# LayerNorm of the second layer's sixteen tiles on VectorE alone, in half tiles of 512 columns

**Trace summary.** One profiled execution on the slowest core, in us unless ns is written; L12 is line 12 of the kernel. 1 busy time (PEld: TensorE's weight loads), 2 busy tenths in 40 slices (PEclk: granted clock), 3 DMA queues, 4 the chain that ended last, 5 costly groups with the idle time before them and its releaser, 6 DMA issues.

```text
span 1281.2 us, 29082 instructions; the slowest of 8 cores (1273.0 to 1281.2 us)
## 1 busy us (share of the span) xinstructions
PE 1158.3 (90%) x9188; PEld 654.3 (51%) x9320; DVE 837.1 (65%) x1488; ACT 726.9 (57%) x1231; POOL 665.0 (52%) x520
## 2 busy tenths in 40 slices
PE   0279999999999999999769999999999999979995
PEld 0136665666666666566535455644444444434442
DVE  0137777777777777777726666257676676775775
ACT  1255766777766677777524556366666666641222
POOL 1015767777776777777745657012222212124787
PEclk9979999999999999999979999999999999999998
DMA  8924444333342222232182662031321103020453
GB/s 179 243 70 67 68 68 67 57 52 51 50 63 34 35 34 35 35 51 34 26 169 77 183 189 99 17 67 34 57 43 35 35 2 79 6 83 32 150 158 122
DMA packets 21604, 94.66 MB, mean 74 GB/s; under 512 B 3280, under 2 KB 3536, under 8 KB 17744
## 3 DMA queue, kind: packets, MB, share of 16 engines
q0 software_dynamic: 9792, 47.32, 23.7%
q1 hardware_dynamic: 11664, 45.48, 10.7%
HBM read 123.33 MB, written 16.78 MB: 109 GB/s over the span
## 4 chain that ended last, share of the span: by engine, by line
PE 77%; DMA 8%; POOL 4%; issue 4%; DVE 3%; ACT 3%; DVEq 0%; ACTq 0%; SPq 0%; POOLq 0%
PE pair L696 11%; PE bank L723 9%; PE pair L518 9%; PE bank L764 8%; PE pair L544 8%; PE pair L505 8%; PE pair L529 8%; DMA sb_oT<-ada_w 3%; PE pair L781 3%; DMA sb_arena<-x 3%; PE pair L794 2%; PE bank L557 2%; DMA sb_arena<-hg_w_out 1%; PE bank L599 1%; PE bank L804 1%
## 5 line engine op out<-in xcount | busy, mean ns | idle before, releaser
L696 PE MATMUL pair<-sb_arena,sb_oT 128*128 128x512 bf16 x1001 | 228.4, 387 | 5.2 <-DMA sb_arena<-hg_w_out 3.7
L356 POOL TENSOR_TENSOR sb_arena<-sb_arena,sb_den 128x512 f32<-128x512 f32 x64 | 66.7, 1042 | 279.5 <-DVE sb_den L1298 279.5
L696 PEld LDWEIGHTS pair<-sb_arena,sb_oT 128*128 128x128 bf16 x1024 | 101.7, 99 | 126.6 <-issue 13.3
L201 POOL TENSOR_TENSOR sb_arena<-sb_arena 128x512 f32<-128x512 f32 x64 | 68.1, 1064 | 147.3 <-DVE sb_arena L1123 142.5
L1276 DVE TENSOR_TENSOR sb_arena<-sb_arena 128x1024 bf16<-128x1024 bf16 x124 | 91.9, 741 | 71.1 <-ACT sb_arena L1047 70.8
L1047 ACT ACTIVATE sb_arena<-pair 128x1024 bf16<-128x1024 f32 x124 | 126.5, 1020 | 20.2 <-PE pair L781 17.3
L341 POOL TENSOR_TENSOR sb_arena<-sb_arena 128x1024 f32<-128x1024 f32 x32 | 84.0, 2625 | 86.9 <-ACT sb_arena L1014 86.8
L518 PE MATMUL pair<-sb_hT,sb_arena 128*128 128x512 bf16 x497 | 122.0, 389 | 7.2 <-ACT sb_arena L873 6.4
L544 PE MATMUL pair<-sb_arena,sb_hT 128*128 128x128 bf16 x2048 | 125.0, 221 | 0.0
L529 PE MATMUL pair<-sb_hT,sb_arena 128*128 128x512 bf16 x510 | 122.0, 382 | 1.1 <-DVE sb_arena L1114 0.2
L505 PE MATMUL pair<-sb_hT,sb_arena 128*128 128x512 bf16 x480 | 116.3, 384 | 7.2 <-DVE sb_hT L1097 4.1
(11 more groups left out here) (113 smaller groups left out, 2065.9 us busy)
## 6 DMA issues: line engine op xcount, KB each, us to landing
out<-sb_arena SPq DMA_DIRECT2D x32, 512.0 KB, 2.9
sb_oT<-ada_w POOLq DMA_DIRECT2D x12, 1024.0 KB, 15.0
sb_arena<-sw_w_in POOLq DMA_DIRECT2D x9, 1024.0 KB, 9.3
sb_oT<-xT SPq DMA_DIRECT2D x4, 2048.0 KB, 16.2
sb_arena<-hg_w_fz POOLq DMA_DIRECT2D x16, 512.0 KB, 8.7
sb_arena<-hg_w_qv POOLq DMA_DIRECT2D x16, 512.0 KB, 6.1
sb_arena<-x SPq DMA_DIRECT2D x16, 512.0 KB, 7.4
sb_arena<-out SPq DMA_DIRECT2D x16, 512.0 KB, 4.6
```

The costliest lines, as they stand in the source:

```text
L696: mm = pe.matmul(banks[(tt % 2) * 2 + nb], oT[:, e, tt * 128:(tt + 1) * 128], w[:, nb * 512:(nb + 1) * 512], start=(e == 0), stop=(e == 15))
```

**Timings so far.**

| what | us |
|---|---|
| median of three runs | 1375.56 |
| lowest and highest of them | 1287.11, 1411.0 |
| the profiled execution's own time | 1282.23 |
| its span on the slowest core (others from 1273.0) | 1281.2 |
| TensorE matmuls busy in the span | 1158.3 (90%) |
| VectorE busy | 837.1 (65%) |
| ScalarE busy | 726.9 (57%) |
| GpSimd busy | 665.0 (52%) |
| stores of whole tiles, 512 KB: issue to landing, median | 2.9 |
| loads of x in layer 1, 512 KB: issue to landing, median | 4.6 |

**Reference program.**

```python
def layer_norm(x, g, b):
    mu = jnp.mean(xf, axis=-1, keepdims=True)
    var = jnp.mean(jnp.square(xf - mu), axis=-1, keepdims=True)
    return (xf - mu) * lax.rsqrt(var + LN_EPS) * g + b

def reference(x, c, ...):             # x: (8, 2048, 1024) float32
    for layer in range(2):
        shift, scale, gate = split(silu(c) @ ada_w[layer] + ada_b[layer])
        h = x * (1.0 + scale) + shift
        if layer % 2 == 0:
            y = hgrn2_mixer(h, ...)   # gated linear recurrence, 16 heads of 128
        else:
            y = swa_mixer(h, ...)     # sliding-window attention, 32 query heads, 4 kv heads
        x = layer_norm(DEEPNORM_ALPHA * x + (1.0 + gate) * y, ln_g[layer], ln_b[layer])
    return x
```

**Change tried.** In layer 1 (`YD = 0`, so all its tiles) the residual update of VectorE goes in halves of 512 columns, as do two new VectorE passes that subtract the mean, multiply by the gain, multiply by the reciprocal root and add the bias. The update in halves is done in layer 0 too. GpSimd has no tile of layer 1 left, and ScalarE computes the reciprocal root alone there. The last tile is stored in two halves.

```diff
         def pool_norm(L):
-            for tt in range(16):
+            for tt in range(16 if L == 0 else YD):          # YD = 0
...
-            for tt in range(16):
-                sp.wait_ge(y_ok, 16 + tt + 1)
+            for tt in range(15):
+                if tt < YD:
+                    sp.wait_ge(y_ok, 16 + tt + 1)
+                else:
+                    sp.wait_ge(yd_ok, 2 * (tt - YD) + 2)
                 sp.dma_start(out=out_d[tt * 128:(tt + 1) * 128, :], in_=xin[1][tt % 4]).then_inc(st_out[tt % 4], 16)
...
+            for nb in range(2):
+                sp.wait_ge(yd_ok, 2 * (15 - YD) + nb + 1)
+                sp.dma_start(out=out_d[1920:2048, nb * 512:(nb + 1) * 512], in_=xin[1][3][:, nb * 512:(nb + 1) * 512]).then_inc(st_out[3], 16)
...
             act.activation(smC[:, 0:1], mvC[:, 1:2], AF.Ln, bias=1e-5, scale=1.0).then_inc(lv_ok, 1)
             act.wait_ge(lv_ok, i + 1)
+            if i > 16 + YD:
+                act.wait_ge(yd_ok, 2 * (i - 16 - YD))
+                act.wait_ge(rstd_ok, i)
             act.activation(smC[:, 1:2], smC[:, 0:1], AF.Exp, scale=-0.5).then_inc(rstd_ok, 1)
+            if i >= 16 + YD:
+                return
...
             for nb in range(2):
+                half = slice(nb * 512, (nb + 1) * 512)
                 dve.wait_ge(c_ps, 2 * i + nb + 1)
                 if i > 0:
-                    dve.wait_ge(res_ok, i)
-                dve.tensor_tensor(tC[L][:, nb * 512:(nb + 1) * 512], banks[(tt % 2) * 2 + nb],
-                                  g1p[L][:, nb * 512:(nb + 1) * 512], ALU.mult).then_inc(gm_ok, 1)
-            dve.wait_ge(ld_x[tt % 4], 16 * (L * 4 + tt // 4 + 1))
-            dve.wait_ge(gm_ok, 2 * i + 2)
-            dve.scalar_tensor_tensor(xa, xa, ALPHA, tC[L], ALU.mult, ALU.add).then_inc(res_ok, 1)
-            dve.wait_ge(res_ok, i + 1)
-            dve.bn_stats(stC[:, 0, :], xa[:, 0:512])
-            dve.bn_stats(stC[:, 1, :], xa[:, 512:1024]).then_inc(bs_ok, 1)
-            dve.wait_ge(bs_ok, i + 1)
+                    dve.wait_ge(res_ok, 2 * (i - 1) + nb + 1)
+                dve.tensor_tensor(tC[L][:, half], banks[(tt % 2) * 2 + nb], g1p[L][:, half], ALU.mult).then_inc(gm_ok, 1)
+                if nb == 0:
+                    dve.wait_ge(ld_x[tt % 4], 16 * (L * 4 + tt // 4 + 1))
+                dve.wait_ge(gm_ok, 2 * i + nb + 1)
+                dve.scalar_tensor_tensor(xa[:, half], xa[:, half], ALPHA, tC[L][:, half], ALU.mult, ALU.add).then_inc(res_ok, 1)
+                dve.wait_ge(res_ok, 2 * i + nb + 1)
+                dve.bn_stats(stC[:, nb, :], xa[:, half]).then_inc(bs_ok, 1)
+            dve.wait_ge(bs_ok, 2 * i + 2)
             if i > 0:
                 dve.wait_ge(lv_ok, i)
             dve.bn_aggr(mvC[:], stC[:, :, :].rearrange("p a b -> p (a b)")).then_inc(mv_ok, 1)
+            if i >= 16 + YD:
+                k = 2 * (i - 16 - YD)
+                if tt == YD:
+                    dve.wait_ge(ld_ln, 64)
+                dve.wait_ge(mv_ok, i + 1)
+                for nb in range(2):
+                    half = slice(nb * 512, (nb + 1) * 512)
+                    dve.scalar_tensor_tensor(xa[:, half], xa[:, half], mvC[:, 0:1], lnp_g[L][:, half], ALU.subtract, ALU.mult).then_inc(yw_ok, 1)
+                dve.wait_ge(rstd_ok, i + 1)
+                for nb in range(2):
+                    half = slice(nb * 512, (nb + 1) * 512)
+                    dve.wait_ge(yw_ok, k + nb + 1)
+                    dve.scalar_tensor_tensor(xa[:, half], xa[:, half], smC[:, 1:2], lnp_b[L][:, half], ALU.mult, ALU.add).then_inc(yd_ok, 1)
+                return
```

More of the change, by code:

```diff
@@ L170, in build_program @@
         c_ps, gm_ok, res_ok, bs_ok, mv_ok = sem("c_ps"), sem("gm_ok"), sem("res_ok"), sem("bs_ok"), sem("mv_ok")
+        yw_ok, yd_ok = sem("yw_ok"), sem("yd_ok")
         lv_ok, rstd_ok, nmr_ok, nrm_ok, lg_ok, y_ok = (
@@ L332, in pool_period @@
             pool_kt(base + 5)
+        YD = 0
         def pool_norm(L):
-            for tt in range(16):
+            for tt in range(16 if L == 0 else YD):
                 i = L * 16 + tt
@@ L463, in sp_program @@
                     sp.dma_start(out=xin[1][n % 4], in_=out_d[n * 128:(n + 1) * 128, :]).then_inc(ld_x[n % 4], 16)
-            for i in range(4):
+            for nb in range(2):
+                sp.wait_ge(yd_ok, 2 * (15 - YD) + nb + 1)
+                sp.dma_start(out=out_d[1920:2048, nb * 512:(nb + 1) * 512], in_=xin[1][3][:, nb * 512:(nb + 1) * 512]).then_inc(st_out[3], 16)
+            for i in range(3):
                 sp.wait_ge(st_out[i], 64)
+            sp.wait_ge(st_out[3], 80)
         F_BANK, Z_BANK, Q_BANK, V_BANK = (3, 2, 3, 1), (0, 2, 0, 2), (2, 3, 0, 3), (1, 1, 1, 0)
@@ L1007, in act_norm @@
             act.wait_ge(mv_ok, i + 1)
-            if i > 0:
+            if 0 < i <= 16 + YD:
                 act.wait_ge(nmr_ok, i)
```

**Forecast.** TensorE bounds the kernel before; VectorE, at 7.6 us a tile over 7.05, becomes the bound. First tile ending near 1168.6, fifteen more to 1282.6 and the half store give 1285 against 1281.2; predicted 1287 us, between 1274 and 1303.

**Effect.** Change in run time: +0.37%.

| | before | after |
|---|---|---|
| median of 20 runs each, us | 1285.54 | 1290.50 |
| lowest, us | 1282.43 | 1287.89 |
| ratio after / before, 95% interval | | 1.0037 (1.0028 to 1.0046) |
| span of the profiled execution, slowest core, us | 1281.2 | 1287.2 |

The kernel became slower by 0.37%, some 4.8 us (3.6 to 5.9): well inside 2%, and clear of zero. Two of the three executions behind the 1375.56 us that stand ahead of the prediction were in a slower state that some executions of either kernel show; the ratio leaves such executions out on both sides.

The account below looks back on a forecast made before the run.

Parts of the forecast that it names:

- its sum: Last stage, VectorE's chain: fifteen tiles at 7.6 us end at 1282.6, half store adds 2.4; 1285 against 1281.2 us.
- its call: Whole kernel: within 2% at 0.93, a gain over 2% at 0.02, a loss over 2% at 0.05.
- VectorE's tile: Last stage: products, updates, statistics, aggregate and four normalising passes take VectorE 7.6 us a tile, over TensorE's 7.05.
- GpSimd's silence gives the update its speed back: Last stage: the residual update's mean of 2160 ns falls back near 1.23 us with GpSimd idle.
- The end of the stage: Last stage: first tile ends near 1168.6 us, VectorE's last at 1282.6, and with the half store 1285.
- the backlog's size: Last stage: the saved tail is spent again as VectorE's backlog, 15 x 0.55 us.
- TensorE's tile: Last stage: 32 output matmuls in an unbroken chain take 7.05 us a tile, from 49 in 10.79 us.
- the last one, from the sum to the time and the call: Whole kernel: set against the lowest time before, 1287.1, and the profiled 1282.2, the prediction became 1287 us.
- The way to the other side: Last stage: half passes without gaps keep TensorE the bound at 7.05 us a tile; span 1273.6, some 8 us less.

**Why the prediction was right in its sum and wrong in its call.**

The main cause of the outcome: VectorE became the bound of the last stage. A tile takes it 7.62 us, against 6.92 us of TensorE's matmuls, and the backlog outweighs the shorter tail. The last product of the stage comes 118.9 us after the first instead of 107.3, which is 11.6 us lost: 14 times 0.70, and 1.7 us in the longer first tile. From there to the end it is 7.6 us instead of 15.5, which is 7.9 us won. The balance, +3.7 us, is in all eight cores' traces; the whole kernel lost 4.8 us (3.6 to 5.9). With one of the two pairs of normalising half passes left out, VectorE's tile fell under TensorE's and the last product was back at 107.3 us; with eight tiles or one on VectorE the last product was late by 7.5 or 1.1 us.

**VectorE's tile, forecast 7.6 us.** It measured 7.62. Dependent half instructions start 0.79 to 0.80 us apart (forecast 0.79), the four normalising passes take 2.66 us (forecast 2.6).

**GpSimd's silence gives the update its speed back.** The forecast was 1.23 us for 1024 columns where it had been 2.16; the two halves take 0.69 each. The Trainium skill, "SBUF — State Buffer", section "Who interferes with whom", says that a VectorE instruction with two inputs in SBUF contends with a GpSimd instruction that reads SBUF, and that the pair of ports which the two engines share is an exclusive lock. The traces agree: 2160 ns beside GpSimd, 2 x 693 without it, and 2.87 us for a half update that began 0.03 us after a GpSimd pass of 2.34 us and ended 0.56 us behind it.

**The end of the stage.** The prediction had VectorE end at 1282.6 us and the store at 1285, from a first product at 1158.4: a stage of 126.6 us. It measured 126.5. The tail that is saved is spent again as backlog, as it said, but the backlog's size was wrong: 15 x 0.55, so 8.3 us, were forecast and 11.6 measured. The 7.05 us for TensorE's tile had been worked out from 49 matmul records in 10.79 us, and some records of that stage are missing (501 matmuls beside 512 weight loads); the products of the kernel before show 6.92. The sum did not suffer by it, because it adds up VectorE's own chain and uses TensorE's rhythm only to say which engine is the slower.

**The step that failed is the last one, from the sum to the time and the call.** The sum was +3.8 us on the profiled execution. The prediction then wrote "Set against the lowest time of before, 1287.1, and the profiled 1282.2, I predict 1287 us", which took the sum from one base and the time from another, and so came out at no change. Its own sum on one base gives 1287.1 + 3.8 = 1290.9 us or, on the later median of before, 1285.5 + 3.8 = 1289.3; measured were 1290.5 against 1285.5. The chances repeat it: 0.93 was put on "within 2%", as though that said "no change", although the sum said slower and the last stage's length differs by less than 0.2 us between cores. A change of 0.37% with an interval of 0.09% on either side can be told from none.

**The term that was missing** is small: the diff also halves the residual update in layer 0, and the sum had nothing for it. The kernel before with that part alone took 1.0013 (1.0002 to 1.0023) of its time, about 1.7 us, of which 0.3 us is in its last stage; the change without that part took 1.0027 (1.0016 to 1.0039), about 3.5 us, hardly other than its last stage's +3.7 us. That layer 0 costs about 1 us is probable by both, but the intervals are as wide as that, and its mechanism is open.

**The way to the other side was mispriced.** The prediction had the span end 8 us earlier if a tile took VectorE 7.05 us. With the update and the passes over 1024 columns a tile took 7.09 us, and the kernel only drew level with before (1.000, 0.9989 to 1.001; its last stage 2.0 us shorter). The forecast took 7.05 us for TensorE's tile too. With TensorE at 6.92 VectorE was still the bound, and the last product stayed 4.1 us late: 2.3 us in 14 tiles, 1.1 us in the first, where VectorE waits for the reciprocal root, and 0.7 us not accounted for. The tail was longer as well, 9.4 us and not the 8.0 of the forecast (5.6 and the store's 2.4).

The Trainium skill, "Perfetto Trace Analysis", section "Optimizing Scalar/DVE Operations", advises larger operations where VectorE is saturated, and broken-up ones where it isn't but holds up others. The first shows here: VectorE was saturated, and the same passes over 1024 columns saved 0.53 us of each tile. The second has no case here, as VectorE is saturated in this stage; the halves did shorten the tail behind the last product (7.6 us against 9.4), which was less than they cost.

**What to carry to other kernels.**

Before work is moved onto an engine, add up the distances from start to start on it for one tile, waits between dependent instructions included, and set them against the engine that bounds the stage: a tail is saved once, a backlog is paid per tile. Moving only the last tile kept most of what the shorter tail gives (0.997 of the time of before). Take both rhythms from the starts of an instruction that comes once a tile, over many tiles, and not from a count of records in a piece of the trace: records can be missing, and a misreading of 0.13 us a tile made an engine that was still too slow look level here. And carry a sum to the end on one base: a forecast of +3.8 us is a forecast of slower, however small beside a threshold.

**What the runs showed of the hardware that was not expected.**

- An operand of one value per partition costs time. The update with a constant took 693 ns at 512 columns and 1226 at 1024; the same operation with a per-partition operand took 745 to 749 and 1284 ns, some 55 ns more each.
- Two dependent half instructions start 0.79 to 0.80 us apart, two independent half passes 0.66 to 0.67 (1.33 us for a pair), although each shows 0.69 to 0.75 us of its own: consecutive ones overlap where the second does not have to wait for the first.
- In the last stage the eight cores agree within 0.2 us before the change (122.7 or 122.8 us) and after it (126.5 us on every one), while they enter it 8 and 12 us apart: differences of a fraction of a microsecond can be read from the stage that the whole kernel's runs can't resolve.
